# Two-block diffusion transformer forward: v-first gated stage, signed queries, half-width grouped sums

### What does this kernel compute?

```python
def gqa_attend(q, k, v):                       # 8 query heads, 2 key heads, d = 64
    qg = q.reshape(B, Q, GQA_KV_HEADS, GQA_GROUP, d)
    s = jnp.einsum('bqgrd,bkgd->bgrqk', qg, k).astype(jnp.float32) * (d ** -0.5)
    p = jax.nn.softmax(s, axis=-1).astype(v.dtype)
    return jnp.einsum('bgrqk,bkgd->bqgrd', p, v).reshape(B, Q, H, d)

def diff_attend(q1, q2, k1, k2, v, lam):
    p1 = softmax(q1 @ k1 * scale); p2 = softmax(q2 @ k2 * scale)
    return (p1 - lam * p2) @ v
...
def sgu_mixer(h, w_in, v_norm, w_s, b_s, w_out):
    z = jax.nn.gelu(h @ w_in, approximate=False)
    u, v = jnp.split(z, 2, axis=-1)            # 1024 columns each
    v = rms_norm_2(v, v_norm)                  # norm over the 1024 columns of one token
    vg = v.reshape(B, n, SGU_CHUNK, SGU_GROUPS, SGU_DIM // SGU_GROUPS)
    mixed = jnp.einsum('gpq,bnqgc->bnpgc', w_s, vg) + b_s.T[:, :, None]
    return (u * mixed.reshape(B, S, SGU_DIM)) @ w_out
...
x = x + g1 * y_lat                             # then norm, modulation and the gated convolution FFN
```

### What was edited?

In the gated stage the weight stream brings v before u. ScalarE squares each v output as it comes, in pieces of 256 columns; VectorE adds the pieces. The inverse root is no longer applied to v but to the spatial weights, one copy per chunk of 128 tokens. The spatial products and the gating run between the u tiles, and the gated result is written over u; its high and low parts wait for the last u tile, since they lie where the inputs of those tiles lie. In the v outputs the loop over input tiles is now outside the loop over tokens.

In the attention layer the queries carry the factor -1/8, so that VectorE's minimum over the scores is the bias of the exponential itself and one small operation per head goes. Each grouped pair now has its own sum of 128 query columns; its low part is taken before the next pair's maxima, no longer after them. TensorE's wait for the context part of the normed input moves from the third projection tile (j = 2) to the fifth (j = 4), the first that reads it. Left out below: the new semaphores and the exact counts of the waits of the output tiles.

```diff
...
         sv = region(4096, 4, 1024)
         ws = small_w[:, 0:512].rearrange("p (g c) -> p g c", g=4)
         bs = small_w[:, 512:1024].rearrange("p (g c) -> p g c", g=4)
+        ws_r = small_w[:, 1024:3072].rearrange("p (n g c) -> p n g c", n=4, g=4)
 
         fh_hi = hid_hi_f[:, :].rearrange("p (k t) -> p k t", t=NX)
...
+                pvs += 2
                 groups.append(gr)
                 for j in range(2):
...
-                if pr["last"]:
-                    gr = pr["group"]
-                    if gr["kind"] == "gqa":
-                        sums[d + 1].append((gr, None, gr["pv"], pr["turn"]))
-                    else:
+                gr = pr["group"]
+                if gr["kind"] == "gqa":
+                    sums[d + 1].append((gr, None, gr["pv"] + pr["half"], pr["turn"]))
+                elif pr["last"]:
                         sums[d + 1].append((gr, 0, gr["pv"], pr["turn"]))
                         sums[d + 2].append((gr, 1, gr["pv"] + 1, pr["turn"]))
...
+                    nc.scalar.activation(q2[:, idx, :], bank(2 * ((t2 + j) % 2) + 1), ACT.Identity,
+                                         scale=1.0 if j < N_NORMED else -GQA_SCALE)\
                       .then_inc(drained[(t2 + j) % 2], 1)
                 else:
                     copy_out(t2 + j, lambda x, y: k2[:, idx, x:y], ALL)
...
+                                         bias=tiny[:, 4 + i % 4:5 + i % 4], scale=-1.0,
                                          accum_out=tiny[:, 8 + i % 4:9 + i % 4]).then_inc(sa["exped"], 1)
...
-                dst = (mix_hi[:, 4 + gr["tile"], gr["q0"]:gr["q0"] + 256] if side is None
-                       else diff_out[:, 2 * gr["tile"] + side, gr["q0"]:gr["q0"] + 256])
-                nc.scalar.activation(dst, bank(7, c1=256), ACT.Copy).then_inc(sa["pv_hi"], 1)
+                if side is None:
+                    x = gr["q0"] + (e - gr["pv"]) * P
+                    dst, src = mix_hi[:, 4 + gr["tile"], x:x + P], bank(7, c1=P)
+                else:
+                    dst = diff_out[:, 2 * gr["tile"] + side, gr["q0"]:gr["q0"] + 256]
+                    src = bank(7, c1=256)
+                nc.scalar.activation(dst, src, ACT.Copy).then_inc(sa["pv_hi"], 1)
...
-            for j in range(SGU_U + SGU_V):
+            for j in range(SGU_V):
                 ahead(N_SGU + j)
                 act.wait_ge(tile_done, N_SGU + j + 1)
-                if j >= SGU_U and (j - SGU_U) % 2 == 0:
+                if j % 2 == 0:
                     continue
-                t = t4 + (j if j < SGU_U else SGU_U + (j - SGU_U) // 2)
-                if j < SGU_U:
-                    dst, src = su[:, j, :], bank(2 * (t % 2) + 1)
-                else:
-                    c = (j - SGU_U) // 2
-                    dst = sv[:, :, c * 256:(c + 1) * 256].rearrange("p (b k) c -> p b k c", b=2)
-                    src = psum[:, 2 * (t % 2):2 * (t % 2) + 2, :].rearrange("p b (k c) -> p b k c", k=2)
-                nc.scalar.activation(dst, src, ACT.Gelu).then_inc(drained[t % 2], 1)
+                c = j // 2
+                t = t4 + c
+                dst = sv[:, :, c * 256:(c + 1) * 256]
+                src = psum[:, 2 * (t % 2):2 * (t % 2) + 2, :].rearrange("p b (k c) -> p b k c", k=2)
+                nc.scalar.activation(dst.rearrange("p (b k) c -> p b k c", b=2), src, ACT.Gelu)\
+                  .then_inc(drained[t % 2], 1)
+                act.wait_ge(drained[t % 2], t // 2 + 1)
+                for k in range(4):
+                    if c or k:
+                        act.wait_ge(s2["sv_sq"], 4 * c + k)
+                    nc.scalar.activation(h_f[:, 0:256], dst[:, k, :], ACT.Square,
+                                         accum_out=tiny[:, 32 + 4 * k + c:33 + 4 * k + c])\
+                      .then_inc(s2["sv_sq"], 1)
+            for j in range(SGU_U):
+                n, t = N_SGU + SGU_V + j, t4 + SGU_V_OUTS + j
+                ahead(n)
+                if j == 1:
+                    act.preload_act_table_set(ROOTS)
+                    act.wait_ge(s2["sv_sum"], 1)
+                    inv_sqrt(tiny[:, 20:24], tiny[:, 16:20], D).then_inc(s2["sv"], 1)
+                act.wait_ge(tile_done, n + 1)
+                nc.scalar.activation(su[:, j, :], bank(2 * (t % 2) + 1), ACT.Gelu)\
+                  .then_inc(drained[t % 2], 1)
             act.preload_act_table_set(ROOTS)
             t5 = t4 + SGU_U + SGU_V_OUTS
-            for i in (0, 1):
-                act.wait_ge(drained[i], t5 // 2)
-            for k in range(4):
-
-                chain.mark(nc.scalar.activation(h_f[:, 5120:6144], sv[:, k, :], ACT.Square,
-                                                accum_out=tiny[:, 16 + k:17 + k]))
-                chain.wait()
-            inv_sqrt(tiny[:, 20:24], tiny[:, 16:20], D).then_inc(s2["sv"], 1)
+            act.wait_ge(tile_done, N_SGU + SGU_U + SGU_V)
             for c in range(8):
-                act.wait_ge(s2["mix_t"], 4 + c + 1)
-                nc.scalar.activation(mix_hi[:, c, :], tmp2[:, c % 2, 0:NX], ACT.Copy)\
-                  .then_inc(s2["mix_hi"], 1)
+                act.wait_ge(s2["gated"], c + 1)
+                nc.scalar.activation(mix_hi[:, c, :], su[:, c, :], ACT.Copy).then_inc(s2["mix_hi"], 1)
             for j in range(OUT_TILES):
                 if j < OUT_TILES - 1:
...
-            def token_major(n, toks, b0, off):
-
+            def token_major(n, toks, b0, off, ready=None):
 
                 for h in range(2):
                     pe.wait_ge(lo_ready, n + h + 1)
                     w_hi, w_lo = (x[:, (n + h) % 2].rearrange("p k m -> p (k m)")
                                   .rearrange("p (k m) -> p k m", k=4) for x in (whi3, wlo3))
-                    for tok in range(toks):
-                        for k in range(4):
-                            kk = 4 * h + k
+                    for k in range(4):
+                        kk = 4 * h + k
+                        if ready:
+                            ready(kk)
+                        for tok in range(toks):
                             xs = slice(off + tok * P, off + (tok + 1) * P)
                             for q, (x, wt) in enumerate(((hi3, w_hi), (lo3, w_hi), (hi3, w_lo))):
                                 mm = pe.matmul(bank(b0 + tok // 2, c0=256 * (tok % 2),
...
                 name, idx = QK_ORDER[j]
-                if j == 2:
+                if j == N_NORMED - 1:
                     pe.wait_ge(norm_out, 8 * 6)
                 if j >= 2:
...
                     if side is None:
-                        for x in range(2):
-                            mm = pe.matmul(bank(7, 64 * x, 64 * x + 64, 0, 256),
-                                           v2[:, k, 512 + 64 * x:576 + 64 * x], pair_pt[:, 2 * k + x, :],
+                        x = (e - gr["pv"]) * P
+                        for r in range(2):
+                            mm = pe.matmul(bank(7, 64 * r, 64 * r + 64, 0, P),
+                                           v2[:, k, 512 + 64 * r:576 + 64 * r],
+                                           pair_pt[:, 2 * k + r, x:x + P],
                                            start=(k == 0), stop=(k == 5))
                     else:
...
             v += 1
-            pair(N_SGU, t4, (LAT, LAT), lambda k: pe.wait_ge(norm_out, 8 * 7 + k + 1))
-            for j in range(2, SGU_U):
-                tile(N_SGU + j, (N_SGU + j) % 4, t4 + j, LAT, in_hi, in_lo)
             for c in range(SGU_V_OUTS):
-                t = t4 + SGU_U + c
+                t = t4 + c
                 slot_free(t)
-                token_major(N_SGU + SGU_U + 2 * c, 4, 2 * (t % 2), NC_)
-
-            pe.wait_ge(s2["sv"], 2)
-            pe.wait_ge(late["sgu"], 32)
-            for c in range(8):
+                token_major(N_SGU + 2 * c, 4, 2 * (t % 2), NC_,
+                            ready=None if c else lambda k: pe.wait_ge(norm_out, 8 * 7 + k + 1))
+
+            def mix(c):
+
+                if c == 0:
+                    pe.wait_ge(s2["ws_r"], 4)
                 if c >= 2:
                     pe.wait_ge(s2["mix_t"], 4 + c - 1)
                 for n in range(4):
                     mm = pe.matmul(bank(4 + c % 2, c0=n * P, c1=(n + 1) * P),
-                                   sv[:, n, c * P:(c + 1) * P], ws[:, c // 2, :], start=True, stop=True)
+                                   sv[:, n, c * P:(c + 1) * P], ws_r[:, n, c // 2, :],
+                                   start=True, stop=True)
                 mm.then_inc(s2["mixed"], 1)
+
+            for j in range(SGU_U):
+                n = N_SGU + SGU_V + j
+                tile(n, n % 4, t4 + SGU_V_OUTS + j, LAT, in_hi, in_lo)
+                if j == 2:
+                    mix(0)
+                if j >= 2:
+                    mix(j - 1)
+            mix(7)
             t5 = t4 + SGU_U + SGU_V_OUTS
             for j in range(OUT_TILES):
...
 
```

(81 more changed lines are left out.)

### What did one profiled run look like?

How to read it: one execution, slowest core, us unless ns; L and a number is a source line. 1 busy time by engine, 2 the same in 40 slices (tenths; PEclk the granted TensorE clock), 3 DMA queues, 4 the chain that set the end, 5 groups by cost and what they waited for, 6 DMA issues and landing times.

```text
span 3085.5 us, 37407 instructions
## 1 busy us (share of the span) xinstructions
PE 2821.5 (91%) x13480; PEld 2205.3 (71%) x13480; DVE 1728.5 (56%) x2490; ACT 1092.3 (35%) x1659; POOL 1149.6 (37%) x545
## 2 busy tenths in 40 slices
PE   1989988999999998989999898789999999799998
PEld 0755566888888764568888677456788779678886
DVE  7839767635446517777665742875653650543143
ACT  4225533221212324533333421564432332343242
POOL 5279312323233259024444322002444434234443
PEclk9999999999999999999999999999999999899999
DMA  6310023323223230034434311001453533122332
GB/s 258 137 68 1 1 89 131 131 94 123 102 95 123 89 109 1 1 116 164 164 137 150 110 67 48 1 1 48 164 190 109 189 124 96 62 82 95 96 96 74
DMA packets 82260, 303.55 MB, mean 98 GB/s; under 512 B 8928, under 2 KB 10464, under 8 KB 81248
## 3 DMA queue, kind: packets, MB, share of 16 engines
q1 hardware_dynamic: 81856, 298.42, 27.9%
q10 hardware_dynamic: 288, 3.55, 0.3%
HBM read 299.83 MB, written 2.10 MB: 98 GB/s over the span
## 4 chain that ended last, share of the span: by engine, by line
PE 76%; DVE 13%; ACT 4%; issue 4%; DMA 1%; POOL 1%; DVEq 0%; SPq 0%; ACTq 0%; POOLq 0%
PE psum L1492 27%; PE psum L1669 12%; PE psum L1205 10%; PE psum L1690 8%; PE psum L1225 3%; PE psum L1243 3%; PE psum L1308 3%; PE psum L1282 2%; PE psum L1579 2%; PE psum L1294 1%; DVE product_scratch L1831 1%; DVE tiny L2227 1%; PE psum L1400 1%; DVE scratch L1759 1%; DVE mixer_space L2027 1%
## 5 line engine op out<-in xcount | busy, mean ns | idle before, releaser
L563 POOL TENSOR_TENSOR w_lo<-w_raw,w_hi 128x1024 fp32r<-128x1024 f32 x346 | 865.9, 2503 | 1883.1 <-ACT w_hi L637 1883.1
L637 ACT ACTIVATE w_hi<-w_raw 128x1024 fp32r<-128x1024 f32 x346 | 366.8, 1060 | 1308.4 <-PE psum L1492 564.2
L1811 DVE SCALAR_TENSOR_TENSOR residual<-psum,modulation,residual 128x512 f32<-128x512 f32 (+1 forms) x168 | 111.7, 685 | 387.0 <-PE psum L1492 198.0
L1836 DVE CUSTOM_DVE_ANT_0 mod_w<-mod_w,conditions 128x1024 f32<-128x1024 f32 x176 | 277.8, 1578 | 4.4
L1669 PE MATMUL psum<-in_hi,w_hi 128*128 128x512 f32 x672 | 262.7, 391 | 7.9 <-DVE small_w L2318 6.9
L1669 PE MATMUL psum<-in_lo,w_hi 128*128 128x512 f32 x672 | 261.5, 389 | 0.0
L1669 PE MATMUL psum<-in_hi,w_lo 128*128 128x512 f32 x672 | 261.5, 389 | 0.0
L1205 PE MATMUL psum<-in_hi,w_hi 128*128 128x512 f32 (+1 forms) x688 | 232.0, 377 | 4.6 <-ACT mixer_space L704 2.5
L1492 PE MATMUL psum<-hidden_hi,w_hi 128*128 128x512 f32 (+1 forms) x768 | 232.8, 358 | 1.0 <-DVE hidden_lo L2105 0.7
L1492 PE MATMUL psum<-hidden_hi,w_lo 128*128 128x512 f32 (+1 forms) x768 | 232.9, 358 | 0.0
L1492 PE MATMUL psum<-hidden_lo,w_hi 128*128 128x512 f32 (+1 forms) x768 | 229.8, 354 | 0.0
(11 more groups left out here) (255 smaller groups left out, 5589.5 us busy)
## 6 DMA issues: line engine op xcount, KB each, us to landing
w_raw<-stream_dram SPq DMA_DIRECT2D x346, 512.0 KB, 4.1
mod_w<-mods_dram SPq DMA_DIRECT2D x176, 512.0 KB, 3.5
mixer_space<-mods_dram SPq DMA_DIRECT2D x12, 512.0 KB, 11.1
small_w<-small_w_dram SPq DMA_DIRECT2D x2, 2048.0 KB, 11.2
in_hi_space<-dft_x_dram SPq DMA_DIRECT2D x2, 2048.0 KB, 9.2
residual<-tokens_dram ACTq DMA_DIRECT2D x1, 3072.0 KB, 13.2
conditions<-conditions_dram SPq DMA_DIRECT2D x2, 1024.0 KB, 5.9
in_lo_space<-mods_dram SPq DMA_DIRECT2D x4, 512.0 KB, 12.3
```

What stands on the lines that cost most here:

```text
L563: nc.gpsimd.tensor_tensor(wlo[:, (j % 2) * 1024:(j % 2 + 1) * 1024], raw3[:, j, :], whi[:, (j % 2) * 1024:(j % 2 + 1) * 1024].bitcast(F32) ...
L637: nc.scalar.activation(whi[:, (j % 2) * 1024:(j % 2 + 1) * 1024], raw3[:, j, :], ACT.Copy).then_inc(hi_ready, 1)
L1811: last = nc.vector.scalar_tensor_tensor(res3[:, m, s0:s1], bank(2 * (t % 2) + b, c1=s1 - s0), M(block_, chunk, m, 1 - b), res3[:, m, s0:s1 ...
L1836: nc.vector.tensor_tensor_reduce(w_tile, w_tile, cvec[:, 0:D], 1.0, 0.0, ALU.mult, ALU.add, dots[:, q:q + 1]).then_inc(mod_done, 1)
```

### How long did it take before?

| | us |
|---|---|
| measured time, median of 3 (3073.9 to 3091.73) | 3074.1 |
| the profiled execution's own time | 3087.24 |
| its span | 3085.5 |
| TensorE matmul busy (91% of the span) | 2821.5 |
| VectorE / ScalarE / GpSimd busy | 1728.5 / 1092.3 / 1149.6 |
| mean granted TensorE clock of the span | 0.972 |
| differential heads, 1915 to 2023 us: TensorE / VectorE / ScalarE busy of 108 | 77.10 / 81.20 / 57.31 |
| grouped heads, 2023 to 2100 us: TensorE / VectorE / ScalarE busy of 77 | 65.28 / 52.04 / 53.88 |
| gated stage, end of the v outputs to the first output tile (2624.19 to 2653.82 us) | 29.63 |
| granted clock, 2580 to 2636 / 2636 to 2657 / 2657 to 2700 us | 0.92 / 0.79 / 1.00 |

### What did the forecast say?

TensorE waiting on the gated stage's chain after v was taken as the main limit to relieve; 17 (gated stage) + 5 (attention layer) + 0 (context wait) = 22 us gained, so 3052 us, range 3040 to 3065.

### What happened to the run time?

New time over old: 0.990, so faster.

| | before | after |
|---|---|---|
| measured time, median us | 3074.15 (3073.9 to 3091.73, 5 runs) | 3048.53 (3044.92 to 3057.86, 5 runs) |
| ratio, 95% interval | | 0.990 [0.9877, 0.9923] |
| span of the profiled execution, us | 3085.5 | 3045.2 |
| mean granted TensorE clock | 0.972 | 0.977 |

A forecast was written before the change was run, and what follows sets the result against it.

The forecast's parts named there:

- context wait: Attention layer, moved wait for the context: worth nothing, since the third tile is held by the head sum after ScalarE's squares.
- main mechanism: Gated stage: the norm and six of eight spatial products hide behind the u tiles; 16 to 17 us with v first.
- 35 - 12 - 10 + 3: Gated stage: 29.6 + 5.5 us before, less 12 remaining and 10 for six products, plus 3 of start waiting.
- Price of the spatial products: Gated stage, TensorE: 2.08 us per feature tile at a low clock, estimated at 1.7, so 10 us for six.
- Waiting at the stage's start: Gated stage: with v first, its first output is paced about as fast as it computes; some 3 us of waiting goes.
- The end of the stage: After the last u tile: two spatial products (about 3.4), gating, high and low parts; 12 us until the first output tile ends.
- The scaled negative in the attention layer: Removing 64 operations of 154 ns saves 0.34 us a pair where VectorE is on the chain; differential heads about 3 us.
- narrow sums: Grouped heads: twice as many half-width sums cost more than half each; TensorE rises, VectorE falls, about 2 us gained.
- way to slower: Narrow sums limit TensorE in sixteen grouped pairs, 1 us each; products between tiles cost 3 us, not 1.7: 3078 us.

### Why was the prediction right, and which of its terms were not?

The main cause of the gain is that the chain behind the gated stage's v outputs (squares, root, scaling, spatial products, gating) no longer keeps TensorE waiting after its last input product: it runs beside the u tiles. The stage fell from 174.6 to 155.0 us, and to 154.9 when this part of the change was made alone. Taken apart: with v first but norm and products both after the last u tile it took 170.6 us; with the norm hidden and the products after, 160.7; with both hidden, 155.0. So 4.0 us come from the new order and the work that it shortens (u and v together 92.2 us in place of 93.8, and 71.4 us from the last input product to the end in place of 73.7), 9.9 from hiding the norm (1.2 of it because the first products then follow an idle TensorE and take 2.09 us in place of 0.91), 5.7 from the products and gatings between the u tiles. Together 19.6 of the 26.7 us that the stages give; the median fell by 25.6.

The prediction said 3052 us, from 17 us in the gated stage, 5 in the attention layer and nothing from the context wait; 3048.5 was measured, inside its range of 3040 to 3065. Its main mechanism holds, the chain hidden behind the u tiles. Three of its sizes were off, and behind one of them the cause was wrong too. The stages gave 26.7 us where 22 were forecast, so the nearness of 3048.5 to 3052 is in part luck: medians of the kernel before in different sets of runs lie up to 11 us apart (3074.15 to 3085.4). In the gated stage itself the forecast added up to 35 - 12 - 10 + 3 = 16, of which it took the upper end, 17; measured was 35.5 - 12.0 - 5.4 + 1.5 = 19.6.

- **Price of the spatial products, the largest miss.** It counted 1.7 us for each feature tile, 10 for six, from a row of 2.08 us. The six took 5.4 us between the u tiles (1.84 for the first two, then 0.89 each). The 2.08 us was a price at the lower clock. The same gap of the kernel before has feature tiles at the higher one, after the same 1.40 us of waiting; rows of its timeline, and the two windows (the granted clock stands third from the end of a line):

```profile
2644.07 1.16 PE L1721 MATMUL psum<-small_w,mixer_space 128*128 128x128 f32 x8 [1.40 <-DVE scratch L2391]
...
2651.74 2.08 PE L1721 MATMUL psum<-small_w,mixer_space 128*128 128x128 f32 x8 [1.40 <-DVE scratch L2391]
```

```profile
2644.07:2645.23 1.16, 1.16 (x8) 0.97 (x8) 1.05 (x3) 0.61 (x1) 0.00 (x0) 1.00 0.00 0
2651.74:2653.82 2.08, 2.08 (x9) 2.08 (x10) 1.94 (x6) 0.61 (x1) 0.00 (x0) 0.50 0.00 0
```

  The granted clock is 1.00 in the first and 0.50 in the second. So the price was 1.16 us standing alone, and it is 0.91 right behind other products, where it counts from the end of the product before. A discount to 1.7 was too small; it is about what the mean clock of the gap would give (2.08 x 0.79 = 1.64). The Trainium skill (TensorE: Matmul & The Clock Gate, What's actually happening) says that the array's clock has just two states, half and full rate, set by its recent activity; the windows at 0.50 and 1.00 agree with the two states. This gave 4.6 us more than forecast.
- **Waiting at the stage's start.** Forecast: 3 us of waiting goes with v first. u and v together took 92.2 us with no products between (48.65 and 43.56) against 93.8 (47.72 and 46.08): 1.6. What the step took for waiting was mostly the lower clock, and that is paid in either order. TensorE first waits 4.4 us for the norm and then starts at the lower level. The windows of v in the kernel after, then the first window of u before, then the row of before in which u waits:

```profile
2509.72:2515.00 5.28, 5.28 (x25) 5.28 (x26) 5.17 (x8) 2.42 (x4) 0.00 (x0) 0.50 0.19 78
2515.00:2558.37 43.37, 43.37 (x362) 43.37 (x362) 3.96 (x6) 19.49 (x38) 16.81 (x7) 1.00 0.26 76
```

```profile
2530.39:2535.54 5.15, 5.15 (x11) 3.23 (x12) 5.04 (x8) 2.29 (x4) 0.00 (x0) 0.51 0.13 52
```

```profile
2545.17 0.50 PE L1205 MATMUL psum<-in_hi,w_hi 128*128 128x512 f32 x1 [1.02 <-POOL w_lo L563]
```

  In v TensorE has no idle time at all. Its first 25 instructions take 5.3 us at 0.50, where 25 at the later 0.12 us each would take 3.0: that is 2.3 of the 2.6 us by which v is longer when it comes first. In u the first 11 took 5.15 us when it came first, where 11 at the later 0.23 us would take 2.5: about 2.6 of the 4.2 us by which u was longer then (47.72 against 43.56). The other 1.5 or so is what the new order gives, and 1.0 of it was a wait for GpSimd's low part of the weights.
- **The end of the stage.** Forecast 12 us from the last u tile to the end of the first output tile. Measured 12.0: the second output tile begins at 2619.45 us, 12.0 after the last u tile; before, that stretch took 35.5. The sum is right, but not by its terms, and that is luck: the two spatial products took 1.95 us, not 3.4, and the chain ran instead through what the forecast did not list, ScalarE's splitting of weights and its Gelu of the last u tile (1.6 us to 2609.05) and a table load of 1.28. The Trainium skill (ScalarE: Activation LUTs, What ACT_TABLE_LOAD costs) puts a switch at about 2.66 us, load and drain together; in the kernel with norm and products after the last u tile the squares began 1.32 us after the Gelu ended, so there the load alone was paid, and the measurement decides.
- **The scaled negative in the attention layer.** Forecast 3 us in the differential heads: 3.1 measured. In the grouped heads 2 us were forecast for both parts together, the negative and the narrow sums; the signed queries alone gave 4.1 there, and 7.2 in the layer (184.1 to 176.9), the same as the whole change. This is the third size that was off.
- **The narrow sums.** They were said to cost some of that back, at more than half of a wide sum each. They do cost more than half, but little: 1.53 against 2.81 us, 2 us of TensorE in all, and none of it shows in the end. Alone they moved the layer by 0.6 us (ratio of the whole 0.9994, interval across 1), on top of the signed queries by nothing: the waiting only moved from the scores to the sums.
- **The context wait.** Worth nothing, as said: the third projection tile starts 4.32 us after its weights begin to be split, before and after, because ScalarE finishes the context norm before it splits those weights and squares for the head sum that goes ahead of the tile. The kernel with the gated stage's part alone, which keeps the old wait, shows the same 4.31. A kernel that moves only this wait was not run.

The way to slower that the prediction named, TensorE as the limit through narrow sums and dear products, did not come: 0.9 us for a product, not 3, and 0.25 us for a group. Its 3078 us needs all eight products at the higher price; with the six that lie between tiles it is 16 + 7.8, some 24 us on 3052, so 3076.

### What carries over to other kernels?

When one engine waits for a chain that needs only part of its product (here v), compute that part first and put the independent rest (u) behind it; then move the chain's own small products into the gaps between tiles, where they also run at the full clock. Before pricing an instruction that is to move, look at the granted clock of the row's own window, not at the mean of the stage, and look for other rows of the same instruction: here 1.16 us stood beside 2.08 in one gap. A stretch that looks paced by its inputs may be a busy engine at the lower clock; compare its idle time and its granted clock before counting on the wait. A small operation between a reduction and what waits for it is worth its whole duration only in the steps where that engine ends last: here 7 us of the 11 that 0.34 us in each of 32 pairs would make.

### What did the runs show of the hardware that was not expected?

- Eight TensorE instructions of 128 columns, float32, took 2.08 us at granted clock 0.50 and 1.16 at 1.00, both after 1.40 us idle: a ratio of 1.8. Right behind other products they took 0.91 us at 1.00, since the time then counts from the end of the product before; so the 2.09 us after 10.0 us idle and this 0.91 differ by a factor of 2.3, by the clock and by the overlap together.
- The granted clock was 0.50 in the window of the last feature tile of the gap before (2651.74 to 2653.82 us), although TensorE had worked 8.04 of the 13.94 us ahead of it and stood idle only 1.40 us just before.
- The sum over v with 64 output rows, 24 instructions, took 2.81 us at 256 columns and 1.53 at 128: halving the columns nearly halves the time, although each keeps its weight load (384 loads of 140 ns on average against 192 of 137).
